# Moving parameter loads to another queue, and casts, evictions and weight sums within the engines' order

### What is the reference?

```python
# D_MODEL 1024, SEQ 2048, DEPTH 4, D_FF 2816
for l in range(DEPTH):
    proj = x @ w_in[l]                       # (B, S, 2176)
    xa, gb, gc, p, uv = split(proj)          # 384, 384, 384, 256, 768 columns
    ya = gb * causal_conv3(gc * xa, w_conv[l])
    yb = (trailing_means(p, (2, 4, 8, 16)) - p) per group @ w_pool[l] * pool_scale[l]
    u, v = split(gelu(uv))
    vh = norm_per_head(v) * sgu_ln_g[l]
    yc = u * ((w_spatial[l] * tril) @ vh per chunk of 128 + b_spatial[l])
    h = layer_norm(ALPHA * x + concat(ya, yb, yc) @ w_o[l], ln1_g[l], ln1_b[l])
    x = layer_norm(ALPHA * h + (silu(h @ w_gate) * (h @ w_up)) @ w_down, ln2_g[l], ln2_b[l])
```

### What does the change do?

GpSimd's queue takes all small parameters of the mixers (in later layers, too), SP's only the input tiles and three small constants. The halo of group 0 is cleared earlier. The casts, transposes and evictions of the first layer, one eviction in the later layers, and the weight sums at the heads of the slabs move in the engines' order. The semaphore `d_par` is split in `d_par` and `d_bt`, and the mask gets one of its own.

```diff
 tensor_program, mixers of layer 0:
-                    if first:
-                        transposes(4 * n + 4)            # after the two p chunks
 ...
                         if j < 2:
                             pool_out(l, n, j)
-                        if first:
-                            transposes(4 * n + 5 + j)
+                        if first and j > 0:
+                            transposes(4 * n + 3 + j)
 ...
                         chunk(l, n, "u", j, m_u, a_u, triple(l, n, j) + 1)
+                        if first and j < 2:
+                            transposes(4 * n + 6 + j)
                         spatial(l, n, j)
 scalar_program (evictions of layer 0 move likewise):
+                    if n == 0 and l > 0:
+                        evict(xtile(l - 1, 1, 10))
                     for t in range(4):
                         value_gelu(l, 4 * n + t)
                     pool_in(l, n, 0)
                     pool_in(l, n, 1)
                     if l > 0 and n < 3:
                         if n == 0:
-                            evict(xtile(l - 1, 1, 10))
 vector_program, mixers:
-                    if first:
-                        cast_in(4 * n + 4)               # before pooling(l, n, 0)
                     pooling(l, n, 0)
                     value_norm(l, 4 * n + 2)
-                    if first:
-                        cast_in(4 * n + 5)
 ...
                     conv_taps(l, n, 0)
-                    if l == 0 and n == 0:
-                        spatial_weights(0)
+                    if first:
+                        cast_in(4 * n + 4)
                     conv_z(l, n, 1)
                     conv_out(l, n, 0)
                     if first:
-                        cast_in(4 * n + 6)
+                        cast_in(4 * n + 5)
                     conv_taps(l, n, 1)
                     conv_z(l, n, 2)
                     conv_out(l, n, 1)
                     if first:
-                        cast_in(4 * n + 7)
+                        cast_in(4 * n + 6)
+                    if l == 0 and n == 0:
+                        spatial_weights(0)
                     conv_taps(l, n, 2)
+                    if n == 0:
+                        e.wait_ge(d_bt, 96 * (l + 1))
                     spatial_bias(l, n, 0)
                     conv_out(l, n, 2)
+                    if first:
+                        cast_in(4 * n + 7)
 vector_program, a slab of column groups:
                             sum_21(g)
                             sum_12(g)
-                            if m0 < m < m0 + nm - 2:
-                                weight_sums_1(l, h, m + 2)
+                            late = m0 + 1 if s == 1 else m0 - 1
+                            if m != late - 1 and m < m0 + nm - 2:
+                                weight_sums_1(l, h, m + 2 if m != late else m + 1)
                             if m > m0:
                                 product_1(l, h, m - 1)
                             sum_11(g)
                             part_22(g)
-                            if m == m0:
+                            if m != late - 1 and m < m0 + nm - 2:
+                                weight_sums_2(l, h, m + 2 if m != late else m + 1)
+                            if m == late:
                                 weight_sums_1(l, h, m + 2)
-                            if m < m0 + nm - 2:
                                 weight_sums_2(l, h, m + 2)
                         product_1(l, h, m0 + nm - 1)
-                        if h == 0 and s == 0 and l + 1 < DEPTH:
+                        if h == 0 and s == 1 and l + 1 < DEPTH:
                             spatial_weights(l + 1)
 gpsimd_program:
+            def column_params(l):
+                p = l % 2
+                e.dma_start(out=GSG[p][:], in_=sgu_gT_d[l]).then_inc(d_par, 16)
+                e.dma_start(out=WC[p][:], in_=w_convT_d[l]).then_inc(d_par, 16)
+                e.dma_start(out=PSC[p][:], in_=pscale_d[l]).then_inc(d_par, 16)
+
+            def spatial_params(l):
+                for k in range(2):
+                    e.dma_start(out=SPARE[2 + k][:, 0:384]..., in_=w_spT_d[l][:, 3 * k:3 * k + 3, :]).then_inc(d_wsp, 16)
+                for j in range(3):
+                    for h in range(2):
+                        e.dma_start(out=BT[64 * h:64 * h + 64, j, :], in_=bass.AP(b_sp_h, ...)).then_inc(d_bt, 16)
 ...
+            column_params(0)
             value_weights(0)
             loads_to(8)
+            e.dma_start(out=maskT[:], in_=c_maskT_d).then_inc(d_mask, 16)
+            spatial_params(0)
             e.wait_ge(g_init, 5)
             pool_weights(0)
 ...
+                    if n == 0:
+                        halo(l, n, 0)
+                        halo(l, n, 1)
                     for t in range(4):
                         value_sub(l, 4 * n + t)
 ...
-                if l + 1 < DEPTH:
-                    pool_weights(l + 1)
 ...                                                       # after the first slab of column groups:
                         if s == 0:
                             loads_to(f0 + 20)
+                            if h == 0 and l + 1 < DEPTH:
+                                pool_weights(l + 1)
+                                e.wait_ge(m_out, otile(l, 15, 1) + 1)
+                                column_params(l + 1)
+                                spatial_params(l + 1)
 sync_program: mixer_params (the same loads) and the load of maskT are gone
```

More of the change, by code:

```diff
@@ L171, in build_program @@
         d_x = [sem(f"d_x{i}") for i in range(NT)]
-        d_id, d_const, d_par, d_wsp, d_gb, d_wp, d_out = (sem(n) for n in ("d_id", "d_const", "d_par", "d_wsp", "d_gb", "d_wp", "d_out"))
+        d_id, d_const, d_par, d_bt, d_mask, d_wsp, d_gb, d_wp, d_out = (sem(n) for n in ("d_id", "d_const", "d_par", "d_bt", "d_mask", "d_wsp", "d_gb", "d_wp", "d_out"))
         d_w = [sem(f"d_w{r}") for r in range(SLOTS)]
@@ L535, in scalar_program @@
                             cast(l - 1, 1, 15)
-                    if first:
-                        evict(4 * n + 4)
                     for j in range(3):
@@ L540, in scalar_program @@
                         if n == 0 and j == 0:
-                            e.wait_ge(d_par, 144 * (l + 1))
+                            e.wait_ge(d_par, 48 * (l + 1))
                         conv_tap(l, n, j)
@@ L544, in scalar_program @@
                             pool_out(l, n, j)
-                        if first:
-                            evict(4 * n + 5 + j)
+                        if first and j > 0:
+                            evict(4 * n + 3 + j)
                         if l > 0 and n == 2 and j == 0:
@@ L550, in scalar_program @@
                         gate_gelu(l, n, j)
+                        if first and j < 2:
+                            evict(4 * n + 6 + j)
                     if n < 2 and l > 0:
@@ L676, in spatial_weights @@
                 e.wait_ge(d_wsp, 32 * (l + 1))
+                e.wait_ge(d_mask, 16)
                 if l > 0:
@@ L794, in vector_program @@
                             value_norm(l, 4 * n + t - 2)
-                    if first:
-                        cast_in(4 * n + 4)
                     if l == 0 and n == 0:
-                        e.wait_ge(d_const, 64)
+                        e.wait_ge(d_const, 48)
                     pooling(l, n, 0)
                     value_norm(l, 4 * n + 2)
-                    if first:
-                        cast_in(4 * n + 5)
                     pooling(l, n, 1)
@@ L935, in pool_weights @@
                         e.dma_start(out=WPBD[l % 2][h * 64:(h + 1) * 64, c, h * 64:(h + 1) * 64], in_=w_pool_d[l, 2 * c + h]).then_inc(d_wp, 16)
+            def column_params(l):
[5 more added lines that the diff above has]
+                for k in range(2):
+                    e.dma_start(out=SPARE[2 + k][:, 0:384].rearrange("p (h t) -> p h t", t=128), in_=w_spT_d[l][:, 3 * k:3 * k + 3, :]).then_inc(d_wsp, 16)
+                for j in range(3):
+                    for h in range(2):
+                        e.dma_start(out=BT[64 * h:64 * h + 64, j, :], in_=bass.AP(b_sp_h, l * 768 + (2 * j + h) * 128, [[0, 64], [1, 128]])).then_inc(d_bt, 16)
             def value_sub(l, i):
@@ L1012, in gpsimd_program @@
                         if t == 1:
-                            halo(l, n, 0)
-                            halo(l, n, 1)
                             if n == 0:
                                 loads_to(base + 8)
+                            else:
+                                halo(l, n, 0)
+                                halo(l, n, 1)
                     keep(l, n, 0)
@@ L1055, in norm_params @@
                     e.dma_start(out=buf[:], in_=bass.AP(ln_h[name], l * D, [[0, 128], [1, D]])).then_inc(d_gb, 16)
[L1057 to L1066, removed]
             e.dma_start(out=VB[0][:, 0:128], in_=c_ident_d).then_inc(d_id, 16)
@@ L1071, in sync_program @@
                 if i == 3:
```

(5 more changed lines are left out.)

### What does the profiler show before the change?

How to read it: one execution, slowest core, us unless ns; L and a number is a source line. 1 busy time by engine, 2 the same in 40 slices (tenths; PEclk the granted TensorE clock), 3 DMA queues, 4 the chain that set the end, 5 groups by cost and what they waited for, 6 DMA issues and landing times.

```text
span 2607.3 us, 42407 instructions; the slowest of 8 cores (2581.3 to 2607.3 us)
## 1 busy us (share of the span) xinstructions
PE 2484.6 (95%) x12512; PEld 1155.0 (44%) x12512; DVE 2024.8 (78%) x3417; ACT 1088.8 (42%) x1728; POOL 975.0 (37%) x1185
## 2 busy tenths in 40 slices
PE   4889999999999999999999999999999999999998
PEld 2344444444444444444444444444444444444443
DVE  3668877778787886787878888768777888777887
ACT  2335434344443543443444353434344454343323
POOL 3241524343444251442534334335144424243432
PEclk8999999999999999999999999999999999999999
DMA  9003627445323164452630334536352034374552
GB/s 216 18 6 53 100 54 124 74 73 90 56 54 57 18 113 75 81 91 48 118 65 17 58 66 75 97 52 117 64 97 41 17 57 82 49 124 79 105 129 83
DMA packets 59438, 195.19 MB, mean 75 GB/s; under 512 B 9808, under 2 KB 12624, under 8 KB 59216
## 3 DMA queue, kind: packets, MB, share of 16 engines
q0 software_dynamic: 46784, 164.78, 36.7%
q1 hardware_dynamic: 12432, 27.71, 3.6%
HBM read 348.83 MB, written 8.39 MB: 137 GB/s over the span
## 4 chain that ended last, share of the span: by engine, by line
PE 80%; DVE 8%; issue 5%; DMA 3%; ACT 1%; SPq 1%; DVEq 0%; POOL 0%; POOLq 0%; ACTq 0%
PE P L317 37%; PE P L361 23%; PE P L275 9%; PE P L312 7%; DMA W<-w_gu_t 2%; PE P L251 2%; DVE SM L598 1%; PE P L265 1%; DMA X<-x 1%; DVE VW L744 1%; DVE SM L603 1%; PE P L295 1%; DVE SM L601 1%; DVE VW L743 1%; DVE X L687 1%
## 5 line engine op out<-in xcount | busy, mean ns | idle before, releaser
L361 PE MATMUL P<-W,BIG 128*128 128x512 bf16 x2816 | 617.1, 379 | 0.0
L275 PE MATMUL P<-XT,W 128*128 128x512 bf16 x1792 | 418.1, 389 | 12.4 <-ACT XT L434 7.6
L361 PEld LDWEIGHTS P<-W,BIG 128*128 128x128 bf16 x2816 | 273.8, 98 | 322.6
L687 DVE SCALAR_TENSOR_TENSOR X<-X,P 128x512 f32<-128x512 f32 x384 | 258.2, 684 | 168.9 <-PE P L361 142.9
L317 PE MATMUL P<-TR,W 128*128 128x512 bf16 x1408 | 338.7, 384 | 29.0 <-DVE VR L756 29.0
L317 PE MATMUL P<-XT,VW 128*128 128x512 bf16 x1408 | 332.8, 380 | 0.3 <-DVE BIG L776 0.3
L317 PE MATMUL P<-XT,W 128*128 128x512 bf16 x1408 | 332.6, 379 | 0.3 <-DVE XT L730 0.3
L275 PEld LDWEIGHTS P<-XT,W 128*128 128x128 bf16 x1792 | 174.5, 100 | 223.9 <-issue 36.3
L479 ACT ACTIVATE SQ<-X,MV 128x1024 bf16<-128x1024 f32 x128 | 147.0, 1148 | 283.9 <-DVE MV L695 283.9
L497 ACT ACTIVATE VR<-P 128x512 f32<-128x512 f32 x176 | 104.8, 596 | 378.1 <-PE P L317 308.2
L982 POOL TENSOR_TENSOR MV<-MV,CNH 128x1 f32<-128x1 f32 x128 | 75.6, 591 | 447.1 <-DVE MV L701 447.1
(11 more groups left out here) (85 smaller groups left out, 3485.3 us busy)
## 6 DMA issues: line engine op xcount, KB each, us to landing
W<-w_gu_t POOLq DMA_DIRECT2D x176, 512.0 KB, 9.3
W<-w_dn_t POOLq DMA_DIRECT2D x88, 512.0 KB, 5.3
W<-w_chunks POOLq DMA_DIRECT2D x28, 512.0 KB, 8.6
X<-x SPq DMA_DIRECT2D x16, 512.0 KB, 15.3
W<-w_o_t POOLq DMA_DIRECT2D x16, 512.0 KB, 9.8
out<-X SPq DMA_DIRECT2D x16, 512.0 KB, 2.7
GBUF<-ln_g SPq DMA_DIRECT2D x8, 512.0 KB, 4.8
BBUF<-ln_b SPq DMA_DIRECT2D x8, 512.0 KB, 7.5
```

The lines of the kernel that those rows point to most:

```text
L275: r = e.matmul(o[:], lhsT=w[:, half, k, :], rhs=XT[:, k, n * 512:(n + 1) * 512], start=(k == 0), stop=(k == 7))
L361: r = e.matmul(o[:], lhsT=ACT_[:, k, i * 128:(i + 1) * 128], rhs=ws[k // 2][:, k % 2, nh * 512:(nh + 1) * 512], start=(k == 0), stop=(k == ...
L687: e.scalar_tensor_tensor(out=xs, in0=xs, scalar=alpha, in1=PS[where[("o", k)]][:], op0=ALU.mult, op1=ALU.add, accum_out=None if kn is None ...
```

### How fast was the old version?

| | before |
|---|---|
| median of 3 runs | 2613.39 us |
| the profiled execution: time | 2608.86 us |
| its span (slowest core; the cores lie between 2581.3 and 2607.3) | 2607.3 us |
| TensorE busy | 2484.6 us, 95% |
| VectorE busy | 2024.8 us, 78% |
| ScalarE, GpSimd busy | 1088.8 us (42%), 975.0 us (37%) |
| SP's issue of the input tiles 0 to 3, then of 4 and up | from 1.50 us, from 29.25 us |
| DMA busy share in 10:60 us of the span | about 1.0 |
| transposes of tiles 4, 8 and 12 start at | 51.20, 96.70, 141.66 us |

### What did the forecast say?

TensorE was taken as the bound, busy 95% of the span. First layer 29 us (11 + 18), slab heads 8 and layers 1 to 3 6 make 43 us together: 2570 us, range 2543 to 2597.

### What happened to the run time?

New time over old: 0.9962, so close to no change.

The changed kernel takes 2604.16 us (median of 7 runs) against 2613.39 us: a ratio of 0.9962, 95% interval 0.9946 to 0.9978. It is faster by about 10 us, where 43 were forecast. All ratios compare with the kernel before on the same chip, and ratios and lengths of stages leave out executions, or cores, that ran at a lower clock.

What follows compares the result with a forecast made beforehand.

Steps and rivals of the forecast that it cites:

- forecast 11 shorter: First layer, token group 0: 7 us from the earlier pool product plus about 4 us from later casts and evictions.
- 8 shorter: Slab heads: later weight sum gains 6 to 19 us over eight second slabs, taken as 8 us.
- The pool weights land near 52 us, and the pool product gains 7 us.: First layer, group 0: pool weights, behind mask and spatial parameters, land at 52 us; the product gains 7 us, not some 20.
- The casts and evictions of token groups 1 and 2 give back 9 us each: First layer: groups 1 and 2 lose about 8 us each to waits, 2 to 3 to half clock; 9 back from each.
- those behind the first pool product in group 0 another 4: First layer, group 0: later casts and evictions save about 4 us of waits and slow clock.
- The weight sum put later gains 0.8 to 2.4 us at the head: Second slabs, third group: one head gains 0.8 us if the clock falls again, 2.4 if not.
- the forecast of 2.9 us: Second slab heads: after the late load at 397.93 us, TensorE resumes near 402.1 after standing 2.9 us.
- The first slabs were taken as unchanged.: First slabs of the column groups: the prediction has no term for them; its slab-head gain covers eight second slabs only.
- The early eviction in layers 2 to 4 (1 to 3, counted from 0) gains 6 us.: Later layers' mixers: early eviction takes most of the three waits of 2.5 us, gaining 6 us.
- The way to a slower end: Near 2630 us if GpSimd's 26 early DMA issues delay the pool product to about 74 us; chance of slower 0.03.

### Why was the prediction wrong?

The forecast was 2570 us in a range of 2543 to 2597; the kernel takes 2604.16. The main cause is that two parts of the change take back most of what it gains. The pool weights of the first layer, left last on GpSimd's queue behind the loads that were moved there, hold TensorE for 31.9 us; with them alone moved ahead of the big loads the kernel took 16 us less. And the later weight sums hold TensorE in every second slab; with that order alone undone it took 14 us less. With both it took 33 us less (2565.85 us; a ratio to the kernel before of 0.9836, where the changed kernel has 0.9962). That this lies near the forecast of 2570 is partly luck, since 15.7 us of it come from a place where the forecast counted nothing.

The forecast gain was 43 us; the slowest cores of the two profiled executions differ by 12.4. Of the 31 us between, 18.6 lie in the first token group of the first layer (forecast 11 shorter, measured 7.6 longer) and 21.7 in the second slabs (8 shorter, 13.7 longer); the first slabs, which the forecast left as they were, gave 15.7 us the other way, and the rest is smaller.

- *The pool weights land near 52 us, and the pool product gains 7 us.* The mechanism was right, the size was the failed term: they let TensorE go at 66.5 us, and the product ran 7.3 us later than before (66.54 against 59.21 us), not 7 earlier. The error is 14 us. Half of it is the queue ahead: its last big load landed at 52.9 us instead of 45.7, while the input tiles, issued from 6.87 us on instead of 29.25, moved beside it. The other half is what stood between: the mask, the spatial parameters and the pool weights themselves, 672 KB, took 13 us behind that load, where an end at 52 us left 6. The Trainium skill, "DMA: Bandwidth & Descriptors", section "Two DMAs through the same engine are not ordered", says that within one queue of an engine descriptors start in order; the trace shows landings and not starts, and these fit: the last big load at 52.9 us, the mask, issued next, at 53.3, and TensorE released by the pool weights, issued last, at 66.5.
- *The casts and evictions of token groups 1 and 2 give back 9 us each, those behind the first pool product in group 0 another 4.* Right in direction in groups 1 and 2: 6.2 and 7.6 us. A wait of 2.91 us for a cast stays in each, because the first cast now stands behind the taps of the first convolution chunk. In group 0 nothing of the 4 us is left in the sum: the group became 7.6 us longer in all.
- *The weight sum put later gains 0.8 to 2.4 us at the head (the first column groups) of each of the eight second slabs.* This step failed. (By its own terms, 3.55 less 2.9 us of standing and 1.62 us of slow products, it is 0.65 to 2.3.) The stall after the change came out near the forecast of 2.9 us (3.13 us; 4.39 at the latest load), but partly by luck: the forecast had it end with the late load, and it is 3.13 us also where the load is in time, set by VectorE's own steps in front of the sum. And it was compared at all eight heads with the one head that had been read, whose load came late. The waits of the kernel before spoke against that: the 29.0 us for VectorE's sum were, but for 0.5 us, 8 waits of 1.83 us in the first slabs and only four of 3.3 to 3.55 at second slabs. The other four second slabs, those of the second token half, had no wait worth counting: they took 61.0 to 61.7 us and now take 63.3 to 66.3. In the four of the first half the load was late, mostly on cores 0, 3, 5 and 6 (62.8 to 68.1 us; 61.7 on most of the others), and the change gained about 3 us there at most, while the cores that had 61.7 lost there, too. The slowest core's eight second slabs became 13.7 us longer in sum.
- *Why the loads were late there was not asked.* Two 512 KB loads of the second norm's parameters start at that very moment. With them held back until the second slab's fourth group, in a kernel with the old order of the second slabs, all second slabs took 61.0 to 61.7 us on every core (one took 63.3), and the kernel took 22 us less than without the holding back. So the late sum treated a symptom at all eight heads, where the cause lay at four.
- *The first slabs were taken as unchanged.* They gave the largest gain: 15.7 us over eight. At the first group VectorE had stood 1.31 us and then done the weight sum late, so that TensorE waited 1.83 us for the next group's sum; the sum now fills the gap. With this order alone undone the kernel took 22 us more, about 16 of them in the first slabs (interval of the ratio to the kernel before 1.0018 to 1.0076, against 0.9946 to 0.9978 for the changed kernel): without this gain, which the forecast did not have, the change would not have been faster at all.
- *The early eviction in layers 2 to 4 (1 to 3, counted from 0) gains 6 us.* The three waits of 2.5 us went, but three of 2.0 us for the pooling came in their place, and the three mixers became 1.5 us shorter in sum.
- *The way to a slower end* named the pool product slipping to the end of the busy DMA stretch, at 74 us. It slipped to 66.5 us, but the groups behind it, which were to recover nothing on that way, gave back 13.7 us.

Which core of two neighbours sees the late loads differs by execution, and why one does and the other does not wasn't tried. The Trainium skill, "HBM Reference", section "Specifications (TRN2)", says that the two cores of a domain share its bandwidth. The trace before would fit that if neighbours in number are such a domain: in three neighbouring pairs (0 and 1, 2 and 3, 6 and 7) one core had clean heads and the other not. No run here shows it, since none took one of a pair away.

### What carries over to other kernels?

Before loads are moved to another queue, list for every load of that queue what is then ahead of it and when its first reader comes: 32 KB of pool weights behind eight big loads, the mask and the spatial parameters made the kernel 16 us slower than the same 32 KB ahead of them. A wait read at one place of a loop has to be looked for at all its places and on the other cores before it is multiplied, and the reason of a late load (what else was issued in that microsecond) comes before an order of work that tolerates it. An in-order engine's work belongs where that engine stands waiting anyway: in the first slabs the sum was moved into such a gap and TensorE's wait of 1.83 us went, in the second slabs it was moved out of one and a wait of 3.13 us came.

### What did the runs show of the hardware?

The same wait costs TensorE differently. After the wait of 3.13 us at 611 us of the changed kernel the next eight products took 1.89 us, after the equal wait at 1872 us 2.72, and the eight behind them 2.79. In both places TensorE was busy before the wait, at a granted clock of 1.00 (the 2.4 GHz level). In 608:616 us the clock stayed there; in 1868:1877 it was 0.81 on average, 1.00 until TensorE went on at 1872.01 and later 0.50, the half level of 1.2 GHz, as in 1874:1875:

```profile
608.00:616.00 8.00, 4.87 (x24) 2.04 (x23) 7.25 (x11) 2.22 (x4) 2.45 (x3) 1.00 1.03 169
1868.00:1877.00 9.00, 5.87 (x21) 2.19 (x19) 6.74 (x10) 2.22 (x4) 2.62 (x4) 0.81 1.05 173
...
1874.00:1875.00 1.00, 1.00 (x4) 0.35 (x3) 0.56 (x1) 0.12 (x1) 0.00 (x0) 0.50 0.88 164
```

The columns are the stretch and its length, then the busy time of TensorE, its weight loads, VectorE, ScalarE and GpSimd with their counts, the granted clock, the DMA share and GB/s. So slabs with the same work and the same wait come in two lengths, 64.6 and 66.3 us. Why the clock fell after one wait and not after the other, no run shows.
